# Value products ahead of the scores in the sliding-window attention steps

## What was changed

In each step TensorE issues the value products of block s-3 first, then the scores of block s and the half gate chunk, and the transposes of block s-1 last, as before. No instruction is added or dropped, and the other engines keep their order.

```diff
                 for s in range(NT + 3):
+                    if s >= 3:
+                        sw_values(NT * g + s - 3)
                     if s < NT:
                         sw_scores(NT * g + s)
                     if 2 <= s < 8:
                         gate_half(SLAB["gate", 13 + g], s - 2)
-                    if s >= 3:
-                        sw_values(NT * g + s - 3)
                     if 1 <= s <= NT:
                         sw_transposes(NT * g + s - 1)
```

## The computation

```python
def swa_prompt(q, k, v, rel_bias, sinks):
    ...
    sc = jnp.einsum('bcqkgd,bcjkd->bckgqj', qc, k_band, preferred_element_type=jnp.float32) * SCALE
    ...
    sc = sc + rel_bias_heads(rel, rel_bias)
    ...
    p = sink_softmax(sc, sinks.astype(jnp.float32).reshape(SWA_KV_HEADS, SWA_GROUP, 1, 1))
    o = jnp.einsum('bckgqj,bcjkd->bcqkgd', p.astype(v.dtype), v_band)
    return o.reshape(b, s, SWA_W)
```

## Baseline

| what | before |
|---|---|
| time, median of three | 1830.65 us |
| profiled execution, its time | 1829.43 us |
| span of its profile | 1827.6 us |
| TensorE busy in the span | 1640.0 us (90%) |
| VectorE busy in the span | 1008.7 us (55%) |
| ScalarE busy in the span | 437.3 us (24%) |
| TensorE's transposes waiting for the low parts, 676 to 822 us | 25.1 us, 12 times |
| ScalarE's high parts waiting for value products, 676 to 822 us | 42.2 us, 14 times |

### Its profile

How to read it: one execution, slowest core, us unless ns; L and a number is a source line. 1 busy time by engine, 2 the same in 40 slices (tenths; PEclk the granted TensorE clock), 3 DMA queues, 4 the chain that set the end, 5 groups by cost and what they waited for, 6 DMA issues and landing times.

```text
span 1827.6 us, 24543 instructions
## 1 busy us (share of the span) xinstructions
PE 1640.0 (90%) x9407; PEld 1516.9 (83%) x9407; DVE 1008.7 (55%) x1875; ACT 437.3 (24%) x913; POOL 593.5 (32%) x311
## 2 busy tenths in 40 slices
PE   2789999998888976868699989999999999999995
PEld 2689999998768975857678889999999999999984
DVE  3645666657742258484944535455455455455458
ACT  4113342434521125352223211101101001001002
POOL 3242232222112330102623133334344334334326
PEclk9989999999998988888899999999999999999998
DMA  4342222222133420003643111111111111111132
GB/s 151 36 115 61 67 75 59 79 63 63 44 93 129 135 63 24 24 24 95 195 138 107 50 35 47 47 39 54 46 34 57 46 33 49 46 33 57 46 130 95
DMA packets 130816, 127.22 MB, mean 70 GB/s; under 512 B 7598, under 2 KB 116522, under 8 KB 130738
## 3 DMA queue, kind: packets, MB, share of 16 engines
q1 hardware_dynamic: 94868, 75.95, 14.0%
q10 hardware_dynamic: 35869, 50.22, 8.9%
HBM read 98.33 MB, written 27.92 MB: 69 GB/s over the span
## 4 chain that ended last, share of the span: by engine, by line
PE 78%; DVE 13%; issue 3%; POOL 2%; DMA 1%; ACT 1%; SPq 0%; ACTq 0%; DVEq 0%; POOLq 0%
PE bank L639 16%; PE bank L640 16%; PE bank L641 16%; PE bank L645 6%; PE bank L647 6%; PE bank L646 6%; PE bank L671 5%; DVE m L1896 1%; PE bank L778 1%; PE bank L779 1%; DVE ssb L1649 1%; DVE kl L1576 1%; PE bank L754 1%; POOL x1b L631 1%; PE bank L753 1%
## 5 line engine op out<-in xcount | busy, mean ns | idle before, releaser
L548 POOL TENSOR_TENSOR ring_h<-raw,att 128x1024 fp32r<-128x1024 f32 x109 | 209.9, 1926 | 1102.7 <-PE bank L641 856.1
L639 PE MATMUL bank<-m_h,ring_h 128*128 128x352 f32 x1056 | 341.8, 324 | 6.3 <-POOL ring_l L549 5.6
L640 PE MATMUL bank<-m_l,ring_h 128*128 128x352 f32 x1056 | 339.5, 321 | 0.0
L641 PE MATMUL bank<-m_h,ring_l 128*128 128x352 f32 x1056 | 339.4, 321 | 0.0
L549 POOL TENSOR_TENSOR ring_l<-raw,ring_h 128x1024 fp32r<-128x1024 f32 x109 | 289.3, 2654 | 8.6
L639 PE MATMUL bank<-ht_h,ring_h 128*128 128x352 f32 x840 | 278.3, 331 | 11.1 <-DVE kt L1541 10.4
L640 PE MATMUL bank<-ht_l,ring_h 128*128 128x352 f32 x840 | 275.6, 328 | 0.0
L641 PE MATMUL bank<-ht_h,ring_l 128*128 128x352 f32 x840 | 275.6, 328 | 0.0
L639 PEld LDWEIGHTS bank<-m_h,ring_h 128*128 128x128 f32 x1056 | 198.9, 188 | 7.1 <-issue 5.9
L640 PEld LDWEIGHTS bank<-m_l,ring_h 128*128 128x128 f32 x1056 | 199.3, 189 | 0.4
L641 PEld LDWEIGHTS bank<-m_h,ring_l 128*128 128x128 f32 x1056 | 198.8, 188 | 0.0
(11 more groups left out here) (266 smaller groups left out, 2716.2 us busy)
## 6 DMA issues: line engine op xcount, KB each, us to landing
raw<-in_w_up SPq DMA_DIRECT2D x44, 512.0 KB, 3.9
raw<-in_w_in SPq DMA_DIRECT2D x35, 512.0 KB, 4.0
raw<-in_w_down SPq DMA_DIRECT2D x22, 512.0 KB, 3.6
d_gate<-gst ACTq DMA_DIRECT2D x48, 176.0 KB, 1.9
gm<-d_gate ACTq DMA_DIRECT2D x8, 528.0 KB, 4.3
d_mfox<-mst ACTq DMA_DIRECT2D x8, 528.0 KB, 3.0
gm<-d_gate ACTq DMA_DIRECT2D x24, 176.0 KB, 2.5
gm<-d_mfox ACTq DMA_DIRECT2D x24, 176.0 KB, 3.3
```

The source lines that it names most:

```text
L548: order.link(nc.gpsimd.tensor_tensor(high, src, zero.to_broadcast(list(src.shape)), ALU.add))
L639: nc.tensor.matmul(out, wh, xh, start=start, stop=False)
L640: nc.tensor.matmul(out, wh, xl, start=False, stop=False)
L641: return nc.tensor.matmul(out, wl, xh, start=False, stop=stop)
```

## Forecast, written ahead of the run

VectorE was taken to set the pace where the change acts. Delay 0.94 less 0.17 us gives 0.77 us a step, times 10 is 7.7 us, giving 1838.4 us, between 1833.5 and 1843.5.

## On the chip

Change in run time: +0.72%.

The changed kernel took 1844.41 us in the median of six runs (1840.25 to 1847.12), against 1830.84 us of the kernel before in the same session (1829.86 to 1832.13). The ratio is 1.0072, with a 95% interval from 1.0060 to 1.0084: slower, by 13.6 us between the medians. The profiled execution took 1844.53 us, its span is 1842.7 us.

What follows compares the result with a forecast made beforehand.

Steps and rivals of the forecast that it cites:

- VectorE sets the pace, TensorE waits for it: Steps where scores and values meet: VectorE runs almost without a gap, idle only 0.17 us, and TensorE waits for it.
- The value products hold up the next scores, behind the emptying of their bank: Turn between steps: four products, 0.92 us, start only once L1825 empties their bank; L1787 starts 0.94 us later.
- The net cost of a step: Per step: scores 0.94 us later, less ScalarE's 0.17 us wait that goes, leaves 0.77 us.
- Ten equal steps: Five steps in each of two groups, where scores and values meet, each lose 0.77 us: 7.7 us.
- Nothing behind hides it: After the groups: TensorE goes on with dense products that wait for the group's end, so the 7.7 us stays.
- The other side, 1824.4 us: VectorE's ten waits for high parts, 6.3 us, vanish and scores come in time: 1824.4 us; chance of faster 0.05.

Runs made afterwards that it cites:

- second trace of the changed kernel: The changed kernel run once more with no edit, for a second trace; 1842.52 us, ratio 1.0050 to the kernel before.

## Afterwards

### Why the prediction had the direction and the mechanism right, and the size too small

The main cause is that VectorE paces the steps and gets its scores late. It worked almost without a gap in a step of 6.46 us; with the value products ahead of the scores it stands idle 1.14 us for the first score bank in a step at full clock, and the step takes 7.41 us. With the scores put back ahead, and the value products still ahead of the gate chunk, that wait was zero, the step took 6.2 us and the kernel 1825.65 us, against 1842.52 us with the full change and 1831.55 us before it in the same session.

- **"VectorE sets the pace, TensorE waits for it": right.** VectorE's busy time in four steps is the same before and after, 24.0 and 24.3 us, while the stretch grows from 25.6 to 31.0 us. The 25 us that TensorE's transposes waited for the low parts were slack, and did not shrink (27.8 us after).
- **"The value products hold up the next scores, behind the emptying of their bank": right.** The first value product of a step starts 0.15 us after VectorE's last read of the bank. That it is the lateness of the scores, and not the early value products, was shown with gate matmuls in their place: six of them ahead of the scores, with the value products last as before, made VectorE wait about 0.76 us in a step at full clock, and the kernel took 1841.24 us.
- **The net cost of a step: mis-sized.** The prediction put the delay of the scores at 0.94 us and the saving of ScalarE's wait at 0.17 us, so 0.77 us net. The trace has 1.93 us from the last read of the bank to the next score operation where it had 0.70, so the delay is 1.23 us. The value products and the first score bank were sized well (1.63 us together, where the prediction had 1.64), but the two hand-overs between engines, from VectorE to TensorE and back, had been put at nothing: they took 0.15 us each. The gain of the early high parts was larger too, 0.27 us a step (6.46 to 6.2 us when the scores stay first): from the start of the scaling to the start of the low parts it was 1.32 us, of which only 0.17 showed as a wait, and became 1.06. So the net is 0.95 us.
- **"Ten equal steps": left out the clock.** In each of the two traces of the changed kernel three of the steps took 8.2 to 8.7 us instead of 7.41: the granted clock fell to its lower level of 1.2 GHz just there, and the slow matmuls lie on the path. In the one trace of the kernel before it stayed at full in these steps. With the change TensorE has more idle time in a step (busy 5.2 of 7.4 us, where it was busy 4.9 of 6.4); that this is why the clock falls fits the traces, but no run isolated it. In the first trace of the changed kernel the two groups together grew, from step 2 to step 7, from 62.2 us to 74.5 us, by 12.3 us: 3.1 us from the three slow steps and about 9.2 us without them. Even at full clock the steps were not equal: the first of the five in a group grew by 0.46 us, the second by 1.22, the rest by 0.95. The predicted 7.7 us lacks the 3.1 us of the clock and 1.5 us of the dearer steps. In the kernel with the new order in one group alone, which took 1838.15 us (6.6 us more than before), one step of that group was slow.
- **"Nothing behind hides it": right within 2 us.** The late end of the attention stretch, 13.5 us in the second trace of the changed kernel, was still 13.1 us at the end of the span (1840.7 against 1827.6 us). In the first trace 17.2 us became 15.1.
- **The other side, 1824.4 us**, in which the waits for ScalarE vanish and the kernel gets faster, needed scores that come in time. They did not in the changed kernel. With the scores put back first that saving did come, and the kernel took 1825.65 us; that this is near the 1824.4 us is in part luck, since the steps gave only 1.7 of the 5.9 us gained.

The trace of the slow step fits what the Trainium skill says in "TensorE: Matmul & The Clock Gate", section "Wait — 56ns, not 53.3ns?": back-to-back matmuls of 512 columns start 426.7 ns apart at the lower clock and 215.7 ns at the higher. Here the value products start 0.43 us apart in the slow step (714.89 to 715.32) and 0.23 us apart in the others, slightly more than the page's 215.7 ns.

The size of the whole stays uncertain by a few us: the two sessions gave 13.6 and 11.0 us between the medians, with intervals of 0.60 to 0.84% and 0.35 to 0.66%. The first profile of the changed kernel was 5.4 us late before the first changed instruction, the second was 0.4 us early there, so that part does not come with the change.

### What to carry to other kernels

Where one engine paces a loop, first ask for which result of the others it turns back soonest, and keep that result at the head of their order; work that only fills may move behind it. The slack of the other engine is not one number: TensorE waited 1.5 us in each step for VectorE's low parts, and still had almost none to spare between the end of the transposes and the next scores: before the change the first score bank was done 0.27 us before VectorE took it up (706.94 and 707.21 us). When a chain is lengthened across engines, add a hand-over for each crossing (0.15 us here), and ask whether the engine that now idles longer will lose its clock.

### What the runs showed that was not expected

**The clock fell inside the steps.** With the value products ahead of the scores TensorE was busy 5.2 of 7.4 us in a step, and its clock fell to the lower level in three steps of each trace; each such step took 0.8 to 1.3 us more. With a quarter of a gate chunk ahead of the scores (busy 5.0 of 7.0 us) it fell in one. With the scores first (5.0 of 6.2 us), and before the change (4.9 of 6.4), it did not fall in these steps. Each order but the first has one trace, so how often the clock falls is not settled.

**A split on GpSimd stalls VectorE at the end of a group.** In the kernel before, four scalings (L1809) that take 1.14 us in other steps took 4.89 us in both groups while GpSimd split the next weight slab. From its timeline:

```profile
715.96 1.89 POOL L548 TENSOR_TENSOR ring_h<-raw,att 128x1024 fp32r<-128x1024 f32 x1 [41.05 <-PE bank L641]
716.06 4.89 DVE L1809 TENSOR_SCALAR p<-p,att 128x256 f32<-128x256 f32 x4
717.93 2.35 POOL L549 TENSOR_TENSOR ring_l<-raw,ring_h 128x1024 fp32r<-128x1024 f32 x1
```

The split starts when the last gate chunk ends. In the kernel with scores first the gate chunk ends later, and the split meets other work, in both groups; from its timeline:

```profile
717.38 1.14 DVE L1809 TENSOR_SCALAR p<-p,att 128x256 f32<-128x256 f32 x4
718.20 2.07 POOL L548 TENSOR_TENSOR ring_h<-raw,att 128x1024 fp32r<-128x1024 f32 x1 [41.15 <-PE bank L641]
718.43 1.28 DVE L1470 TENSOR_TENSOR ptw_l<-bank,ptw_h 128x512 fp32r<-128x512 f32 x2
...
720.35 2.37 POOL L549 TENSOR_TENSOR ring_l<-raw,ring_h 128x1024 fp32r<-128x1024 f32 x1
720.50 2.36 DVE L1828 CAST ot_h<-o 128x256 fp32r<-128x256 f32 x1
```

Now the scaling runs at its 1.14 us, and a cast of 0.29 us takes 2.36 us: VectorE loses 2.1 us in each group instead of 3.75. That is the likely reason why this order gained more than its steps explain; no run isolated it. The changed kernel has the stall too (4.98 and 2.78 us for the four scalings of the two groups in its first trace, 4.98 and 4.99 in its second), so it explains nothing of the loss. The Trainium skill, in "SBUF — State Buffer", section "SBUF: two separate sides", says that a VectorE operation in a two-port mode, or with two inputs in SBUF, and GpSimd share one pair of ports as an exclusive lock, and that the one that comes second blocks. The trace agrees in kind: a single operation of VectorE stretches to about the length of the GpSimd operation beside it (2.36 us beside 2.37), while the low parts (L1470), which have one of their two inputs in PSUM, keep their 1.28 us beside the split.
